# Opening stages of a transformer kernel in another order: norm sums before the modulation matmuls, rows in two halves, bias table copied per pair of heads, rotary tables fetched later

## The diff under test

- x and the identity are loaded first, x is transposed while the first modulation block is under way, and squares, sums, the root and its spread over the partitions are made in `setup`, beside the modulation matmuls.
- The four modulation blocks come in the order 0, 2, 1, 3, so that shift and scale of rows 0 to 3 are complete after two blocks; rows 0 to 3 are scaled then, rows 4 to 7 after all four. `mod` and `norm` h1 are left empty, and TensorE does not wait at their fences.
- The copy that writes the bias table is cut into four of 1 MB, one for each pair of heads; the first is issued between rows 2 and 3, the other three behind the last row, and the bias load of a pair waits for its own copy alone. The first bias load and the copy of the other table are issued behind q and k of the first pair.
- Six rotary tables (1 MB in all) leave the opening; SyncE's queue fetches them at the start of the merge of the first block.

Cut to its core; the hunks left out move code of the norm into the helpers called here.

```diff
@@ -393,8 +398,9 @@
                 return ap.rearrange("(a d) -> a d", d=128)
             b_mod, norm_g = w["b_mod_2"], w["norm_g_2"]
-            loads = [(ident[:, :], w["const_ident"])]
-            loads += [rows(V_BADA, 0, r128(w["b_ada"][0])), rows(V_GMIX, 0, r128(w["g_mix"][0])),
+            sp.dma_start(ident[:, :], w["const_ident"]).then_inc(s_ident, 16)
+            load_mod(sp, 0)
+            loads = [rows(V_BADA, 0, r128(w["b_ada"][0])), rows(V_GMIX, 0, r128(w["g_mix"][0])),
                       rows(V_C, 0, r128(w["c"][0])), rows(V_C2, 0, r128(w["c_2"][0])), rows(V_CC, 0, r128(w["c_ctx_2"])),
                       rows(V_BMOD, 0, b_mod.rearrange("l (a d) -> (l a) d", d=128))]
...
-            sp.dma_start(RPB[0:120, 48:79], w["na_rpb"][0].rearrange("h a b -> (h a) b")).then_inc(s_rpb, 16)
             sp.wait_ge(s_rpb, 16)
             sp.dma_start(rows_na, RPB[0:120, :]).then_inc(s_rpb, 16)
-            sp.wait_ge(s_t5v, 2)
-            sp.dma_start(rows_t5, T5V[0:8, :]).then_inc(s_t5, 16)
         def act_tables(act):
             x = w["x"][0].rearrange("(a p) d -> p a d", p=128)
-            loads = [(OH[0:33, :], w["const_bucket"]), (REL[0:32, :], w["rel_bias"])]
-            loads += [(XROWS[a], x[:, a, :]) for a in range(4)]
+            for a in range(4):
+                act.dma_start(XROWS[a], x[:, a, :]).then_inc(s_x, 16)
+            for dst, src in ((OH[0:33, :], w["const_bucket"]), (REL[0:32, :], w["rel_bias"])):
+                act.dma_start(dst, src).then_inc(s_rel, 16)
+            act.wait_ge(s_zero, 1)
+            act.dma_start(RPB[0:120, 48:79], w["na_rpb"][0].rearrange("h a b -> (h a) b")).then_inc(s_rpb, 16)
+            loads = []
             for k in range(4):
                 loads += [(LAMV[:, :, k, :], w["diff_" + ("lq1", "lk1", "lq2", "lk2")[k] + "_2"].unsqueeze(0).to_broadcast([128, 2, 64]))]
             loads += [(SK[:, :, :], w["swa_sink_2"].unsqueeze(0).to_broadcast([128, 2, 16]))]
-            loads += [(TAB[k][:, :], w["const_" + k]) for k in TAB]
+            loads += [(TAB["colmask"][:, :], w["const_colmask"])]
             for dst, src in loads:
                 act.dma_start(dst, src).then_inc(s_load, 16)
             assert len(loads) * 16 == sum_loads
-        sum_vec = (1 + 6 + 6 + 5) * 16
-        sum_loads = (2 + 4 + 4 + 1 + len(TAB)) * 16
-        def load_mod(sp, g):
-            sp.dma_start(WMOD[:, g], wada[:, :, 512 * g:512 * g + 512]).then_inc(s_wmod[g], 16)
+        sum_vec = (6 + 6 + 5) * 16
+        sum_loads = (4 + 1 + 1) * 16
+        ROTARY = ("cos_hd", "sin_hd", "cos_mla", "sin_mla", "rot_hd", "rot_mla")
+        MOD_ORDER = (0, 2, 1, 3)
+        def load_mod(sp, n):
+            g = MOD_ORDER[n]
+            sp.dma_start(WMOD[:, n], wada[:, :, 512 * g:512 * g + 512]).then_inc(s_wmod[n], 16)
...
@@ -489,6 +500,9 @@
                     load_split(sp, s, 7, 2, 1, cols(win2[l], 7 * 128 + C_Z + 2048))
             elif k == "merge":
                 if s["subs"] == 2:
+                    for name in ROTARY:
+                        sp.dma_start(TAB[name][:, :], w["const_" + name]).then_inc(s_rotary, 16)
                     def body(t, u, i):
                         for j in range(2):
@@ -1598,6 +1612,7 @@
         def load_bias(act, s, i):
             if s["name"] == "dil":
+                act.wait_ge(s_spread[i], 16)
                 src = bass.AP(tensor=scratch_t5.tensor, offset=scratch_t5.offset + 2 * i * 131072 + 128,
                               ap=[[1023, 128], [131072, 2], [1, 896]])
                 act.dma_start(BT[:, :, :], src).then_inc(S["bias"], 16)
@@ -1622,14 +1637,11 @@
                     act_high(act, nxt, t, 2, 1)
             def prologue():
+                act_proj_qk(act, s, 0, 0, 0, True)
                 if s["first"]:
-                    act.wait_ge(s_t5, 32)
                     load_bias(act, s, 0)
-                    if s["name"] == "dil":
-                        act.wait_ge(s_rpb, 32)
-                        act.dma_start(scratch_na, rows_na.rearrange("(h a) j -> h (a j)", h=8).unsqueeze(1).to_broadcast([8, 64, 1920])).then_inc(s_na, 16)
-                act_proj_qk(act, s, 0, 0, 0, True)
+                    act.wait_ge(s_rpb, 32)
+                    act.dma_start(scratch_na, rows_na.rearrange("(h a) j -> h (a j)", h=8).unsqueeze(1).to_broadcast([8, 64, 1920])).then_inc(s_na, 16)
                 act_qk_high(act, s, 0, 0, 0)
                 act_proj_v(act, s, 0, 0, 0, True)
                 if name not in ("mla", "swa"):
...
@@ -1896,11 +1916,29 @@
                 last = act.activation(squares(kc, lo, n), x, ACT.Square)
             last.then_inc(S["square"], 1)
+        def act_root(act, s):
+            act.wait_ge(S["square_mm"], s.base["square_mm"] + 1)
+            nt = tiles_of(s["ctx"])
+            sums = bank(norm_bank(s), 2 * nt).rearrange("p (a e) -> p a e", e=2)
+            act.activation(RT[:, 0:nt], sums[:, :, 0], ACT.Sqrt, scale=1.0 / s["size"], bias=EPSB[:, :]).then_inc(S["rstd"], 1)
+        def scaled_row(s, kc):
+            return (SQ if s["what"] == "h1" else TU)[:, kc % 2]
+        def act_rounded(act, s, kc):
+            act.wait_ge(S["scaled"], s.base["scaled"] + kc + 1)
+            for x, lo, n, a, b in norm_source(s, kc):
+                last = act.activation(HR[:, kc, lo:lo + n], scaled_row(s, kc)[:, lo:lo + n], ACT.Identity, bias=b)
+            last.then_inc(S["high"], 1)
         def act_norm(act, s):
             nk = s["nk"]
             if s["what"] == "h1":
-                warm_root(act)
-            if s["what"] in ("h1", "h2", "layer"):
+                return
+            if s["what"] in ("h2", "layer"):
                 for j in range(2 if s["what"] == "layer" and s["l"] == 0 else 1):
                     act_high(act, Stage("first", h_end=None).at(s.base), 0, 0, j)
...
-            def low(kc):
-                dve.wait_ge(S["high"], s.base["high"] + kc + 1)
-                for x, lo, n, a, b in norm_source(s, kc):
-                    last = v.scalar_tensor_tensor(out=HL[:, kc, lo:lo + n], in0=TU[:, kc % 2, lo:lo + n], scalar=b,
-                                           in1=HR[:, kc, lo:lo + n].bitcast(F32), op0=ALU.add, op1=ALU.subtract)
-                last.then_inc(S["low_row"], 1)
-                v.drain()
             for kc in range(s["nk"]):
-                for x, lo, n, a, b in norm_source(s, kc):
-                    dst = TU[:, kc % 2, lo:lo + n] if split else x
-                    last = v.scalar_tensor_tensor(out=dst, in0=x, scalar=a, in1=bank(4 if lo == 0 else 5, n), op0=ALU.mult, op1=ALU.mult)
-                if s["what"] == "gfinal":
-                    last.then_inc(S["fin"], 1)
-                if split:
-                    last.then_inc(S["scaled"], 1)
-                    if kc:
-                        low(kc - 1)
+                dve_scaled(dve, s, kc)
+                if split and kc:
+                    dve_low_row(dve, s, kc - 1)
             if split:
-                low(s["nk"] - 1)
+                dve_low_row(dve, s, s["nk"] - 1)
         def latent_parts(s, g, kc):
...
@@ -2040,41 +2073,65 @@
         def pe_stage(pe, s):
             k, l = s.kind, s["l"]
             if k == "setup":
+                vectors, first = stages[1], stages[2]
+                def turn_x(kc):
+                    if kc >= 4:
+                        pe.wait_ge(S["mm_ev"], kc - 3)
+                    for a in range(4):
+                        last = nc.tensor.transpose(bank(4 + kc % 4, 128, 128 * a), XROWS[a][:, 128 * kc:128 * kc + 128], ident[:, :])
+                    last.then_inc(S["x_t"], 1)
+                def parts_of(n):
+                    pe.wait_ge(s_wmod[n], 16)
+                    mod_parts(bank(4 + n), lambda kc: WMOD[:, n, kc, :], 0).then_inc(s_mod, 1)
+                def totals_of(n):
+                    pe.wait_ge(S["mod_copy"], vectors.base["mod_copy"] + n + 1)
+                    for e in range(4):
+                        m = 4 * MOD_ORDER[n] + e
+                        last = mm(bank(3, 2, 64 + 2 * m), MPS[:, n % 2, 128 * e:128 * e + 128], PICK[:, :], start=True, stop=True)
+                    last.then_inc(S["mod_sum"], 1)
+                pe.wait_ge(s_ident, 16)
+                pe.wait_ge(s_x, 64)
+                for kc in range(4):
+                    turn_x(kc)
                 pe.wait_ge(s_vec, sum_vec)
                 for j, n in ((0, 128), (1, 128), (2, 100)):
                     last = nc.tensor.transpose(PS[:, 128 * j:128 * j + n], VROW[0:n, j, :], ident[0:n, 0:n])
                 last.then_inc(s_setup, 1)
-                pe.wait_ge(s_load, sum_loads)
+                for kc in range(4, NK):
+                    turn_x(kc)
+                pe.wait_ge(s_rel, 32)
                 pe.wait_ge(s_zero, 2)
+                pe.wait_ge(s_vecs, 1)
                 for hf in range(2):
```

(263 more changed lines are left out.)

## The computation

```python
def first_block(x, c, ...):
    ada = silu(c) @ w_ada[i] + b_ada[i]
    shift1, scale1, gate1, shift2, scale2, gate2 = split(ada, 6)
    h = rmsnorm(x, g_mix[i]) * (1 + scale1) + shift1
    qa, ka, va, qb, kb, vb, ga, gb = split(h @ w_in[i], split_at)
    oa = mixture_of_dilations(qa, ka, va, rel_bias)       # adds a bias per head and distance
    ob = neighbourhood_attention_2d(qb, kb, vb, na_rpb[i])
    x = x + gate1 * ((sigmoid(ga) * (oa @ w_branch_dil) + sigmoid(gb) * (ob @ w_branch_na)) @ w_out)
    ...                                                   # h2, up, conv, gelu, down
# then second_block: two layers of three attentions, whose q and k are rotated by cos/sin tables
```

## The kernel as it stood

| what | value |
|---|---|
| median of 3 runs | 4046.56 us (4041.6 to 4046.8) |
| profiled execution: its time, its span | 4038.93 us, 4037.2 us |
| TensorE busy | 3728.0 us, 92% of the span |
| VectorE, ScalarE busy | 2144.2 us (53%), 1403.9 us (35%) |
| chain that ended last, by engine | PE 80%, DVE 10%, ACT 3%, DMA 1% |
| TensorE busy in 0 to 100 us | 52.40 us |
| first projection matmul; last of the 8 rows done | 61.39 us; 71.14 us |
| bytes moved, DMA | 273.29 MB |

### Its profile

The page is one execution under the profiler, slowest core; times in us unless marked ns, Lnnn a source line. Parts: engine busy times, 40 slices in busy tenths (PEclk is TensorE's granted clock), DMA queues, the critical chain, the costliest instruction groups (busy, mean ns, idle before and its releaser), DMA issues.

```text
span 4037.2 us, 55626 instructions
## 1 busy us (share of the span) xinstructions
PE 3728.0 (92%) x20595; PEld 2870.6 (71%) x20595; DVE 2144.2 (53%) x3596; ACT 1403.9 (35%) x2502; POOL 0.2 (0%) x4
## 2 busy tenths in 40 slices
PE   5998989998899999999798999989999999798998
PEld 3665778876777787777586667876668777576666
DVE  3555355554455526777524555244553777535644
ACT  2443233333233313444312444132332444424432
POOL 0000000000000000000000000000000000000000
PEclk8999999999899999999899999989999999899999
DMA  7453335542101121111121111211113111121122
GB/s 254 145 140 83 93 100 166 166 132 84 27 26 31 37 63 42 36 36 36 32 63 37 27 27 43 63 52 37 33 40 84 46 48 47 37 78 37 37 63 78
DMA packets 491968, 273.29 MB, mean 68 GB/s; under 512 B 40169, under 2 KB 477509, under 8 KB 491822
## 3 DMA queue, kind: packets, MB, share of 16 engines
q1 hardware_dynamic: 470770, 249.98, 21.9%
q10 hardware_dynamic: 21052, 21.33, 1.7%
HBM read 269.05 MB, written 10.32 MB: 69 GB/s over the span
## 4 chain that ended last, share of the span: by engine, by line
PE 80%; DVE 10%; ACT 3%; issue 2%; DVEq 2%; DMA 1%; ACTq 0%; SPq 0%
PE ps L560 76%; PE ps L976 3%; PE ps L925 2%; DVE w_low L556 1%; ACT w_high L546 1%; DVE neg_max L840 1%; DVE probs L1384 1%; DVEq L1265 1%; ACT probs L808 1%; DMA w_raw<-in_w_in 1%; DVE probs L829 0%; DVE y_low L2422 0%; DVE probsT L1033 0%; DVE y_and_merged L1393 0%; DVE h_low L1964 0%
## 5 line engine op out<-in xcount | busy, mean ns | idle before, releaser
L560 PE MATMUL ps<-h_high,w_high 128*128 128x512 f32 (+1 forms) x3432 | 1284.3, 374 | 65.4 <-DVEq L2626 22.2
L560 PE MATMUL ps<-h_low,w_high 128*128 128x512 f32 (+1 forms) x3432 | 1247.9, 364 | 0.0
L560 PE MATMUL ps<-h_high,w_low 128*128 128x512 f32 (+1 forms) x3432 | 1244.9, 363 | 0.0
L560 PEld LDWEIGHTS ps<-h_high,w_high 128*128 128x128 f32 x3432 | 652.8, 190 | 231.8 <-issue 88.0
L556 DVE TENSOR_TENSOR w_low<-w_raw,w_high 128x1024 fp32r<-128x1024 f32 x374 | 448.5, 1200 | 629.5 <-ACT w_high L546 605.7
L560 PEld LDWEIGHTS ps<-h_high,w_low 128*128 128x128 f32 x3432 | 653.1, 190 | 104.0
L560 PEld LDWEIGHTS ps<-h_low,w_high 128*128 128x128 f32 x3432 | 654.5, 191 | 92.6 <-issue 2.2
L546 ACT ACTIVATE w_high<-w_raw 128x1024 fp32r<-128x1024 f32 x374 | 387.7, 1038 | 609.5 <-PE ps L560 494.7
L808 ACT ACTIVATE probs<-ps,neg_max 128x768 f32<-128x768 f32 (+1 forms) x240 | 194.5, 814 | 443.3 <-DVE neg_max L840 443.2
L560 PE MATMUL ps<-probsT,v 128*128 128x512 f32 (+4 forms) x736 | 285.8, 557 | 10.4 <-DVE probsT L1033 8.8
L840 DVE TENSOR_REDUCE neg_max<-ps 128x1 f32<-128x768 f32 (+1 forms) x240 | 196.7, 847 | 177.4 <-PE ps L560 166.1
(11 more groups left out here) (229 smaller groups left out, 4011.5 us busy)
## 6 DMA issues: line engine op xcount, KB each, us to landing
w_raw<-in_w_in SPq DMA_DIRECT2D x436, 256.0 KB, 3.1
y_and_merged<-in_w_mod SPq DMA_DIRECT2D x96, 256.0 KB, 3.1
w_raw<-in_w_branch SPq DMA_DIRECT2D x96, 256.0 KB, 3.0
w_raw<-in_w_up SPq DMA_DIRECT2D x88, 256.0 KB, 4.2
y_and_merged<-in_w_ada SPq DMA_DIRECT2D x64, 256.0 KB, 3.3
w_raw<-in_w_out SPq DMA_DIRECT2D x48, 256.0 KB, 3.0
w_raw<-in_w_down SPq DMA_DIRECT2D x44, 256.0 KB, 2.9
y_and_merged<-in_w_ada SPq DMA_DIRECT2D x4, 2048.0 KB, 19.8
```

The source lines that it names most:

```text
L560: return nc.tensor.matmul(*a, **kw)
```

## Measured

The edit cost 1.2% of the run time.

| what | before | after |
|---|---|---|
| median | 4046.35 us | 4093.27 us (4088.51 to 4102.07, 4 runs) |
| ratio | | 1.0121, 95% interval 1.0102 to 1.0140 |
| profiled execution: time, span | 4038.93, 4037.2 us | 4102.07, 4100.3 us |
| TensorE busy in 0 to 100 us; in 100 to 200 us | 52.40; 98.27 us | 42.17; 69.84 us |
| last of the 8 rows done | 71.14 us | 54.36 us |

The ratio is estimated from all runs, the medians alone give 1.0116.

What follows compares the result with a forecast made beforehand. The first 100 us were taken as bound by latency, then DMA, not TensorE. An 18 us earlier TensorE start, at most 27 us from the rows, less 1 to 2 us for rotary tables, gave about 20 us: 4026 us, range 4017 to 4038.

Steps and rivals of the forecast that it cites:

- the rate of the copies: Behind the last row, some 8 MB still to move at 233 GB/s take about 34 us, from 44 to 78 us.
- The slow side: Three small copies ahead of the first bias load, later rotary loads stalling the merge: 4049 us; chance of slower 0.01.
- The rows: Opening: the last of 8 scaled rows done at about 44 us, 27 us earlier, the most that could be gained.
- The gain that was expected: Whole kernel: about 20 us gained in the first 100 us, nothing changed from there to the end.
- The rotary tables: Fetched at the merge instead of the opening, they can give back 1 to 2 us.
- a start 18 us earlier: If the weight block lands only behind the remaining copies, TensorE starts anew at 78 instead of 96.3 us.

## Looking back

### Why the prediction was wrong

**Main cause of the measured outcome.** Cutting the bias table's copy per pair of heads made the outermost dimension of each copy 2 instead of 8, and each then ran on 2 of the 16 DMA engines. The DMA share stood at 0.13 and 52 GB/s through the copies, each 1 MB took 20 us, ScalarE, whose queue issues them, was held 41 us, and the first bias load and a weight block behind them landed late (37.3 and 30.55 us, against 4.6 and 3.2 us in the median; the block had the other table's copy, on 8 engines, ahead of it as well). It is shown by one kernel with the same copies written with the 128 repetitions outermost: 4030.24 us against 4093.27 us. The cut alone, in the kernel before, took 4099.06 us against 4045.78 us. The rest of the change gains: with one copy of the old shape (8 heads outermost) it took 4037.71 us, 8.1 us less than before, and with the four copies over all engines 15.5 us less.

**The step that failed: the rate of the copies.** The prediction took 8 MB that remain to be moved at the 233 GB/s of a window of the kernel before, hence 34 us. That rate was of copies with 8 heads outermost beside weight loads. The three copies of 2 heads are 3 MB at 52 GB/s, 60 us by that rate for them alone, and the copy of the other table was not issued before 109.1 us. The first scores of a pair are made in four steps. TensorE was to begin the third, which the weight block holds until 100.4 us in the kernel before, at 78 us; it began it at 141.75 us, because the first bias load had landed only at 134.5 us. The profile before had the hint: with the copy of 8 heads running, the share stood near one half, not near one.

```profile
46.00:58.00 12.00, 3.00 (x13) 2.94 (x14) 6.24 (x10) 7.20 (x13) 0.00 (x0) 0.50 0.51 209
```

That row is of the kernel before, with its 4 MB copy under way: 0.51 is 8 of 16 engines. Three shapes thus give 0.13 with 2 outermost, 0.51 with 8, 0.94 to 1.04 with 128 (the share is a rough measure and can pass 1). The profile gives the mean of the 16 engines and not each of them, so the number of engines is worked out from these shares. By the same windows, one engine moves 26, 26 and 21 to 22 GB/s, an estimate from 52, 209, and 338 and 352 GB/s: the wide copies are not faster by the order of their addresses, but by the number of engines. Work per engine explains the durations as well. One 4 MB copy over 8 engines (0.5 MB each) let its bias load go 25.4 us after its issue, and one 1 MB copy over 2 engines (0.5 MB each) 25.3 us after.

The Trainium skill, "DMA: Bandwidth & Descriptors", section "Why a DMA increments its semaphore by 16 and not by 1", says that a DMA uses the largest number of engines up to 16 that divides the slowest dimension (of a size other than 1) of both of its patterns, and its section "Rules for kernel authors" warns that an outermost dimension under 16 confines a DMA to at most that many engines. All three shares measured here agree.

**The slow side had the right place and the wrong size.** The prediction named small copies in ScalarE's queue ahead of the first bias load as the strongest way to a loss, and gave it 4049 us and a chance of 0.01 for slower. It thought of them as the same bytes in the same queue, and had no term for the issue itself. Yet the issues of copies that pile up in a queue hold the engine that issues them: with the four copies issued back to back in the kernel before they took 0.42, 10.02, 19.70 and 19.70 us. With the third and the fourth copy of the changed kernel issued later, behind bias loads, no issue to this queue took over 7.2 us, and the kernel still took 4076.23 us: its first bias load landed after 25.3 us and not 4.6 us, and weight blocks took up to 24.5 us.

**The rows were gained, but the term was too large.** The last row was expected at 44 us instead of 71.1 us and came at 54.4 us: 17 and not 27 us. TensorE was the limit, with one gap of 3 us. The transposes could not be finished before the small vectors landed at 19.3 us (they stand behind a 2 MB block in the queue now), and then 4 transposed groups, the bias products (3.6 us), two of the four modulation blocks (7 us) and the norm's sums and spread (3 us) ran one behind the other until 38.6 us. The last totals were ready at 44.7 us, where 35 us was expected; from there the last four rows took the 9 us that were expected. The sum had counted the arrival of the blocks and not the products that remain between them.

**The gain that was expected is there in part, and its size came near by a change that was not in the prediction.** The prediction was 4026 us, 20 us less than before. With the copy in its old shape, 8 heads outermost, the kernel took 4037.71 us, a gain of 8.1 us and not 20, just inside the forecast range (up to 4038 us). With the copies over all engines it took 4030.24 us. There the last row was done at 52.2 us and not at 44 us, but the windows with the copies in them moved 338 and 352 GB/s instead of 233 GB/s. The weight block which landed at 96.3 us in the kernel before was there at 80.6 us. In both kernels it held VectorE, and by that TensorE, in the first scores. TensorE waited 8.4 us in the kernel before, not the 20.2 us that the block was under way, and 4.3 us here. First two lines of the kernel before, then the same two with the copies over all engines:

```profile
96.29 1.06 ACT L546 ACTIVATE w_high<-w_raw 128x1024 fp32r<-128x1024 f32 x1 [11.59 <-DMA w_raw<-in_w_in]
100.36 0.79 PE L560 MATMUL ps<-k_high,q_high 64*128 64x512 f32 x2 [8.43 <-DVE neg_max L826]
...
80.58 1.06 ACT L560 ACTIVATE w_high<-w_raw 128x1024 fp32r<-128x1024 f32 x1 [7.48 <-DMA w_raw<-in_w_in]
84.64 0.80 PE L574 MATMUL ps<-k_high,q_high 64*128 64x512 f32 x2 [4.33 <-DVE neg_max L840]
```

So TensorE began the third step of the scores 15.7 us earlier than in the kernel before, which is about the 15.5 us of the whole kernel. Here the path was as predicted: a start 18 us earlier was expected. Whether the kernel before would gain by a wide copy alone was not run.

**The rotary tables** were to give back 1 to 2 us. From the last common landmark before the merge (ScalarE's split of a weight block) to the first `w_out` load behind it, the changed kernel lost 2.4 us against the kernel before, and the one with the copies over all engines 3.2 us. No run had this part alone.

### What to carry to other kernels

Before a DMA is cut, look at the outermost dimension that is left: with 2 and 8 the copies here ran on that few engines, and the DMA share in the window shows it as that number over 16. A slow DMA costs twice, by what lands behind it and by holding the engine that issues the next one; read the lengths of issue instructions in the queue's rows. When a rate is taken from a window, ask which pattern made it before it is applied to another.

### What the runs showed of the hardware that was not expected

- A 1 MB copy from DRAM to DRAM with 2 outermost moves at 52 GB/s, and the issue of a third and a fourth one in the same queue holds the issuing engine for 19.7 to 20.7 us each; with 128 outermost three such issues take 1.88 us together.
- A small load can be very late while most DMA engines are idle: a 256 KB weight block needed 30.55 us, against 3.2 us in the median, while the share in the windows beside it was 0.13 to 0.63. That its parts on the few busy engines came last fits this, but no view shows single engines.
- TensorE's granted clock was 0.50 (1.2 GHz) in the windows from 70 to 100 us, with no work, and 0.64 in the window from 100 to 110 us, when it had work again. The hold costs some slow matmuls besides: at 102 us they start 0.43 us apart, at 108 us 0.23 us apart.
